# A depthwise convolution's inputs: four shifted loads against three and a copy on ScalarE

**Trace summary.** One profiled execution on the slowest core, in us unless ns is written; L12 is line 12 of the kernel. 1 busy time (PEld: TensorE's weight loads), 2 busy tenths in 40 slices (PEclk: granted clock), 3 DMA queues, 4 the chain that ended last, 5 costly groups with the idle time before them and its releaser, 6 DMA issues.

```text
span 1653.4 us, 29309 instructions; the slowest of 8 cores (1629.0 to 1653.4 us)
## 1 busy us (share of the span) xinstructions
PE 1343.9 (81%) x11094; PEld 729.0 (44%) x11094; DVE 893.2 (54%) x1552; ACT 469.3 (28%) x829; POOL 374.6 (23%) x369
## 2 busy tenths in 40 slices
PE   3469987797454787868955999888899999999995
PEld 2236754355233443334534555354444544544442
DVE  5675258127739658756010359887633233233886
ACT  2247242112222465411433420012300411401322
POOL 4323001804701839602800000000000000000433
PEclk8779999999677797889987999999999999999998
DMA  8634451575989451127168324500222112112112
GB/s 179 148 103 123 108 162 38 117 195 158 196 203 240 139 146 26 49 60 184 38 167 215 72 45 139 129 1 27 51 52 41 37 26 52 26 26 52 77 64 77
DMA packets 58822, 164.80 MB, mean 100 GB/s; under 512 B 14623, under 2 KB 31199, under 8 KB 50333
## 3 DMA queue, kind: packets, MB, share of 16 engines
q1 hardware_dynamic: 51373, 119.40, 25.4%
q0 software_dynamic: 6160, 41.44, 13.5%
q10 hardware_dynamic: 1152, 2.10, 0.4%
HBM read 162.56 MB, written 38.72 MB: 122 GB/s over the span
## 4 chain that ended last, share of the span: by engine, by line
PE 51%; DVE 19%; DMA 11%; POOL 8%; issue 7%; ACT 2%; DVEq 1%; SPq 0%; POOLq 0%; ACTq 0%
PE PS L1152 19%; PE PS L1162 16%; PE PS L1176 7%; DMA WSL<-winsc 4%; PE PS L1341 4%; DMA XJ<-usc 2%; DMA XS<-xp 2%; POOL XH L971 2%; POOL XH L970 2%; POOL SCR L969 2%; POOL SCR L968 2%; DMA WA<-winsc 1%; PE PS L1200 1%; DVE G L1919 1%; DVE XH L1625 1%
## 5 line engine op out<-in xcount | busy, mean ns | idle before, releaser
L1162 PE MATMUL PS<-WSL,H 128*128 128x512 bf16 x1088 | 241.5, 379 | 9.0 <-DVE H L2068 9.0
L1399 ACT ACTIVATE H<-PS,VECS 128x432 bf16<-128x432 f32 (+1 forms) x160 | 98.3, 622 | 311.3 <-PE PS L1152 311.3
L962 POOL DMA_DIRECT2D WSL<-wall x26 | 14.6, 560 | 755.6 <-PE PS L1162 312.1
L1152 PE MATMUL PS<-XB,WSL 128*128 128x440 bf16 (+1 forms) x800 | 162.4, 361 | 17.7 <-DMA W<-wall 8.3
L1162 PEld LDWEIGHTS PS<-WSL,H 128*128 128x128 bf16 x1088 | 105.9, 98 | 138.4 <-issue 11.0
L2142 DVE TENSOR_TENSOR R<-PS,R 128x512 f32<-128x512 f32 x136 | 94.0, 691 | 124.1 <-PE PS L1162 124.1
L2068 DVE TENSOR_TENSOR H<-H 128x432 bf16<-128x432 bf16 (+1 forms) x160 | 69.8, 446 | 127.4 <-ACT H L1399 126.5
L1176 PE MATMUL PS<-XB,WSL 128*32 128x220 bf16 (+1 forms) x2048 | 128.1, 424 | 9.0 <-ACT XH L1398 9.0
L1152 PE MATMUL PS<-X,WSL 128*128 128x432 bf16 (+1 forms) x640 | 122.6, 353 | 5.6 <-DVE X L2124 5.6
L1152 PEld LDWEIGHTS PS<-XB,WSL 128*128 128x128 bf16 x800 | 79.5, 101 | 93.5 <-issue 30.2
L1152 PE MATMUL PS<-X,WS 128*128 128x432 bf16 (+1 forms) x640 | 119.6, 347 | 0.0
(11 more groups left out here) (213 smaller groups left out, 2093.2 us busy)
## 6 DMA issues: line engine op xcount, KB each, us to landing
WSL<-wall POOLq DMA_DIRECT2D x26, 1024.0 KB, 9.6
X<-gsc SPq DMA_DIRECT2D x32, 523.0 KB, 13.6
WSL<-winsc SPq DMA_DIRECT2D x12, 1024.0 KB, 8.0
WA<-winsc SPq DMA_DIRECT2D x8, 1024.0 KB, 6.8
XS<-xp SPq DMA_DIRECT2D x15, 512.0 KB, 7.3
R<-xp SPq DMA_DIRECT2D x15, 512.0 KB, 5.6
yp<-R SPq DMA_DIRECT2D x15, 512.0 KB, 2.6
WS<-wall POOLq DMA_DIRECT2D x5, 1024.0 KB, 9.2
```

What stands on the lines that cost most here:

```text
L1152: ins = MM(PS[:, b, 0:nt], lhsT=wm[:, kc, o4 * 128:(o4 + 1) * 128], rhs=rhs[:, kc, :], start=(kc == 0), stop=(kc == 7))
L1162: ins = MM(PS[:, b, :], lhsT=cols(act, 128 * r, 128)[:, kc, :], rhs=wm[:, kc, :], start=(kc == 0 and bias is None), stop=(kc == 7))
L1399: return ACT.activation(out=out, in_=in_, func=func, bias=bias, scale=scale)
```

**Timings so far.**

| what | value |
|---|---|
| median of 3 runs | 1656.24 us (1654.19 to 1661.36) |
| profiled execution: time, span | 1654.52 us, 1653.4 us |
| spans of the eight cores | 1629.0 to 1653.4 us |
| granted TensorE clock, mean of the slowest core | 0.915 |
| busy share of the span: PE, DVE, ACT, POOL | 81%, 54%, 28%, 23% |
| first and last convolution product start (L1224) | 388.4 us, 565.6 us |
| in 440 to 480 us: PE, DVE, ACT busy; mean DMA share | 20.31, 16.01, 15.02 us; 0.91 |
| in 500 to 520 us: PE, DVE, ACT busy; mean DMA share | 9.09, 18.70, 3.02 us; 1.04 |
| in 540 to 568 us: PE, DVE, ACT busy; mean DMA share | 18.07, 16.87, 16.22 us; 0.45 |
| TensorE's longest wait for VectorE's pre_c work (L1139 <- L1817) | 21.0 us |

**Task.**

```python
proj = x @ w_in + b_in                      # u | GLU | gate_a | gate_b
y, h_re, h_im = s5_scan(u, ...)             # 64 groups, complex state, sequential over tokens
z = gelu(y); za = z * sigmoid(z @ w_glu + b_glu); pa = za @ w_a_out
glu = cg[..., :1024] * sigmoid(cg[..., 1024:])
hist = concatenate([conv_buf, glu], axis=1)         # 30 rows of history
cv = causal_depthwise_conv(hist, conv_w, conv_b)    # 31 taps, each channel by itself
cv = silu(layer_norm(cv)); pb = cv @ w_b_out + b_b_out
mix = (sigmoid(gate_a) * pa + sigmoid(gate_b) * pb) @ w_o + b_o
x = layer_norm(ALPHA * x + mix); x = layer_norm(ALPHA * x + relu(x @ w_ff1)**2 @ w_ff2)
```

**Patch.** X4 is loaded in three shifts (0, 1, 2), each a token longer than before. ScalarE copies the fourth group of partitions from the third, one token on: four pairs of copies per block, one pair per channel set j. For block 0 all four pairs stand before the first convolution tile; for block c+1 two pairs stand after the eviction of tile t = 3 of block c and two after that of t = 4. The first convolution tile of a block waits for the fourth pair. The semaphores of VectorE's run steps become one, which leaves one for the copies.

```diff
-    X4 = K.sb("X4", [128, 2, 10852], BF16)
+    X4 = K.sb("X4", [128, 2, 10860], BF16)
...
-    D_RUN = {t: sig(f"d_run{t}", 4) for t in (0, 1, 2, 4)}
+    D_RUN = sig("d_run", 4)
+    A_X4 = sig("a_x4", 4)
...
     def x4(c):
-        base = (c % 2) * 10852
-        return view(X4, base, [(2092, 4), (1, 2092)]), view(X4, base + 8368, [(621, 4), (1, 621)])
+        base = (c % 2) * 10860
+        return view(X4, base, [(2093, 4), (1, 2093)]), view(X4, base + 8372, [(622, 4), (1, 622)])
...
-            for s in range(4):
-                src = gsc[128 * c:128 * c + 128, s:s + 2092].rearrange("(j c) t -> c j t", c=32)
+            for s in range(3):
+                src = gsc[128 * c:128 * c + 128, s:s + 2093].rearrange("(j c) t -> c j t", c=32)
                 SP.dma_start(out=xv[32 * s:32 * s + 32], in_=src).then_inc(*x4_in[c % 2].inc())
-                src = sgsc[128 * c:128 * c + 128, s:s + 621].rearrange("(j c) t -> c j t", c=32)
+                src = sgsc[128 * c:128 * c + 128, s:s + 622].rearrange("(j c) t -> c j t", c=32)
                 SP.dma_start(out=xsv[32 * s:32 * s + 32], in_=src).then_inc(*x4_in[c % 2].inc())
...
             if t == 0:
                 PE.wait_ge(*AT["x4", c])
+                PE.wait_ge(*A_X4.at(c, 3))
...
+        def fourth_shift(c, groups):
+            xv, xsv = x4(c)
+            ACT.wait_ge(*AT["x4", c])
+            for j in groups:
+                act(xv[96:128, j, 0:2092], xv[64:96, j, 1:2093], AF.Copy)
+                act(xsv[96:128, j, 0:621], xsv[64:96, j, 1:622], AF.Copy).then_inc(*A_X4.inc(c, j))
+
+        fourth_shift(0, range(4))
         for k in range(40):
             c, t = divmod(k, 5)
             ACT.wait_ge(*P_CV.at(0, k))
...
             act(tokens(CVN, t)[:, c, :], PS[:, BANK["cv", 0, k], 0:NT_OF[t]], AF.Identity, V("conv_b", c)).then_inc(*A_CV.inc(0, k))
+            if t >= 3 and c < 7:
+                fourth_shift(c + 1, range(2 * t - 6, 2 * t - 4))
             ssm_in("C", k)
             pre_c(k)
```

More of the change, by code:

```diff
@@ L993, in scan_carry @@
             if t != 3:
-                POOL.wait_ge(*D_RUN[t].at(0, 3))
+                POOL.wait_ge(*D_RUN.at(min(t, 3), 3))
             if t == LAST:
@@ L1882, in run_step @@
             tt(x[:, :, :, :, l], x[:, :, :, :, l], m1, ALU.add)
-            TTm(out=x[:, :, :, :, l], in0=x[:, :, :, :, l], in1=m2[:, :, ::-1, :], op=ALU.add).then_inc(*D_RUN[t].inc(0, l - 1))
-            DVE.wait_ge(*D_RUN[t].at(0, l - 1))
+            TTm(out=x[:, :, :, :, l], in0=x[:, :, :, :, l], in1=m2[:, :, ::-1, :], op=ALU.add).then_inc(*D_RUN.inc(min(t, 3), l - 1))
+            DVE.wait_ge(*D_RUN.at(min(t, 3), l - 1))
         def u_chunk(g, i):
```

**Estimate beforehand.** It took the convolution stage as bound by state-space input products waiting for queued weight loads, then GpSimd's scan, not by TensorE. Minus 7 us for loads plus 5 to 10 for copies came near zero: 1657 us, range 1645 to 1669.

**After the run.** Run time went up by 1.4%.

The changed kernel takes 1678.11 us (1677.27 to 1679.92, 4 runs) against 1655.22 us; the ratio is 1.0136, 95% interval 1.012 to 1.0153: slower by 1.4%. All eight cores moved: their spans are 1663.3 to 1678.9 us, where they were 1629.0 to 1653.4 us.

A forecast was written before the change was run, and what follows sets the result against it.

The forecast's parts named there:

- That TensorE stands about 5 us at a boundary between blocks: Convolution stage: two quarters of the copies come after the previous block's last tile, so TensorE stands about 5 us there.
- That a copy costs what an eviction's slope gives: ScalarE's copies: 0.81 ns an element plus 170 ns fixed, so 1.87 us for 2092, 0.67 us for 621, 81 us in all.
- That ScalarE has the time: ScalarE was said to have time for the added copies, estimated at 10.2 us per block and 81 us in all.
- That two boundaries lie on the chain of waits up to the scan and give back 5 to 10 us: Boundaries before tiles 15 and 20, in the two weight loads' stretch: first partly hidden, second bare, giving back 5 to 10 us.
- That the late boundaries have 9 us of slack before the scan ends: Late block boundaries of the convolution: about 9 us of slack, as TensorE finishes by 569 us and GpSimd's scan runs until 580.
- That the start is absorbed: Before the first block: the bare 10 us of copies is absorbed by VectorE's set-up, for which TensorE waits 21 us anyway.
- That the shorter loads take about 7 us off the chain: Two state-space weight loads queue behind convolution inputs; one shift less saves 3.6 us per block ahead of each, about 7 us.

**Why the prediction was wrong.**

The prediction said 1657 us, no change that matters, as the sum of 7 us saved in transfers and 5 to 10 us of copies. The kernel took 1678.11 us, slower by 1.4%.

**The main cause** is the new wait of TensorE for ScalarE at the first tile of each block of channels: 95.7 us on the slowest core in eight waits of 8.7 to 16.2 us. About 73 us of them take the place of other waits that TensorE had in this stage before; the rest shows, so that on that core the convolution ends 23 us later (588.6 against 565.6 us) and the kernel 25.5 us. With all copies left in place and only TensorE's wait taken away (the products over the 96 partitions that the loads fill, which leaves their durations as they were), the convolution ended 3.9 us later than before instead of 28.3, as the median of the eight cores. The ratio fell from 1.0136 to 1.0062 and, timed again, 1.0069, with intervals up to 1.0113. On dies whose four cores all had a mean granted clock of 0.904 or more, that kernel took as long as the one before: 1646.5 against 1646.0 us, and in the second timing 1646.3 against 1644.1, where the whole change took about 25 us more. So the wait carries nearly all of the loss; the copies by themselves cost about the 5 us that the shorter loads save.

**That TensorE stands about 5 us at a boundary between blocks: this step failed.** The prediction took the first two pairs of copies as hidden behind the last tile and counted only the two pairs after it. TensorE needed about 1.8 us for a block's last tile (478.4 to 480.2 us before tile 20), so it had done that tile long before the first two pairs, 5.0 us, were through. All four pairs lie bare, 10.0 us of copies and an eviction of 0.62 between them; the second block's wait, with nothing else in the way, was 10.1 us, and the mean of the eight 12.0.

**That a copy costs what an eviction's slope gives: right.** Estimated were 1.87 and 0.67 us, measured 1935 and 703 ns; all 64 copies kept ScalarE busy for 79.9 us against an estimate of 81. The size of the work was never the error; its place was.

**That ScalarE has the time: right and beside the point.** ScalarE's busy share is 33% in the end. But it did its work in the program's order, and what stood before the copies could wait for others: the copies for tile 20 stood behind an eviction that had waited 3.73 us for VectorE, and TensorE's wait there was 16.2 us. The Trainium skill says of ScalarE's, VectorE's and GpSimd's queues that they are strict FIFO (PSUM — Partial Sum Buffer, Engine vs sequencer instructions). The trace agrees. Six PSUM banks lie between TensorE and ScalarE's evictions of the convolution: with the copies in place and no wait for them, TensorE waited at most 2.7 us at a time on core 1 for such an eviction. A wait for the copies makes ScalarE's lateness TensorE's own: with copies of only 4 columns, which cost next to nothing, the wait alone still brought a ratio of 1.0048 (1.0011 to 1.0086) and waits of up to 9.67 us.

**That two boundaries lie on the chain of waits up to the scan and give back 5 to 10 us: mis-sized.** TensorE's waits before tiles 15 and 20 were 12.5 and 16.2 us. The fourth state-space input product, which the scan waits for, came at 501.14 us instead of 487.80 on the slowest core and 17.5 us later as the median of the eight; the scan on GpSimd started 13.3 us later on the slowest core.

**That the late boundaries have 9 us of slack before the scan ends: misread.** The prediction had TensorE done by 569 us and waiting for the scan until 580. In the trace of the kernel before, TensorE was busy for 15.17 of the 16 us from 566 to 582: dense products and the first input product of the next token tile follow the convolution in its order. Its wait for the scan was this one:

```profile
581.58 0.62 PE L1200 MATMUL PS<-XL,WSL 128*128 128x55 bf16 x16 [0.83 <-ACT XH L1398]
```

It was 0.8 to 2.5 us on the eight cores, so hardly any slack was there. The late boundaries cost 13.7, 11.1 and 14.3 us, the convolution ended 23 us later, and the first input product of the next tile came 22.9 us later (594.75 against 571.82 us), while the scan ended only 13 us later. TensorE's wait for the scan is gone from the stage, and the convolution's end leads the chain.

**That the start is absorbed: right.** TensorE's first wait was 8.7 us, and the set-up on VectorE stood in the chain until 435 us, as before.

**That the shorter loads take about 7 us off the chain: near in size, but not where it was looked for.** With the three loads alone the fourth input product came 10.1 us earlier on one core, but 1.9 us earlier as the median of the eight; the convolution ended at the same time, the ratio was 0.9978 (0.9957 to 1.0), and on the dies described above the kernel took 5.0 us less, give or take 1.7. With the copies in place the saving was nothing: loading the fourth shift as well gave 1.0144 against 1.0136. So even a free copy would have brought 0.2 to 0.3%.

**What to carry to other kernels.**

Work that moves from a transfer to an idle engine is priced by where it stands in that engine's queue: everything before it, with all its waits, now lies ahead of whoever waits for the result. Count a piece of it as hidden only if the engine that waits has work as long beside it, tile by tile; here TensorE had 1.8 us to hide 5 us behind. And before paying for a shorter load, ask for the time with the load shortened and nothing else: here it was 0.2 to 0.3%.

**What the runs showed of the hardware.**

ScalarE's copy of 32 partitions from SBUF to SBUF in bf16 has nearly the slope of the evictions of 32 partitions from PSUM in f32: from 1935 ns for 2092 columns and 703 ns for 621, 0.84 ns a column and 183 ns fixed, where 533 ns for 448 and 377 ns for 256 give 0.81 and 170. The Trainium skill gives 186 ns and 0.833 ns an element for an activation with immediate operands (ScalarE: Activation LUTs, What ACT_TABLE_LOAD costs); the estimate by it is 1929 and 703 ns, and the trace agrees.

A contraction over 96 partitions instead of 128, and rows that begin at odd elements (a pitch of 2093 in place of 2092), left the products' durations as they were: 290, 349 and 574 ns as minimum, median and maximum in the kernel before, in the changed kernel and in the one with the loads alone.
